# Attention values in fp32r: value rows as weights, split probabilities moving, both branches in one sum

### What is the reference?

```python
p = masked_softmax(s, m)                       # per branch: exp(s - max) / max(sum, 1e-20)
o_sel = einsum('bhgqm,bhqmd->bhgqd', p, vg)    # selected branch
o_win = einsum('bhgcqk,bckhd->bcqhgd', p_w, vwin)   # window branch
gates = sigmoid(gate_logits)
o_attn = gates[..., 0:1] * o_cmp + gates[..., 1:2] * o_sel + gates[..., 2:3] * o_win
```

### What was edited?

The values, high and low fp32r part side by side (128 keys by 64 + 64 columns), become the weights; the transposed probabilities, split into fp32r parts of two steps each (256 columns), move. GpSimd multiplies a row of probabilities by gate / row sum ahead of the transposes, so that both branches go into one PSUM sum. The high part of the transposes is evicted by ScalarE, the low part by VectorE, at every step. The sum comes out transposed; ScalarE copies it to SBUF, TensorE turns it back, and VectorE adds the halves from the high and low values. For t > 0 the order of the steps is pair of heads, branch, head. The scores run four steps ahead instead of two.

```diff
-STEPS = [(t, h, b) for t in range(NT) for h in range(NH) for b in range(NB)]
+STEPS = [(0, h, b) for h in range(NH) for b in range(NB)]
+STEPS += [(t, 2 * i + e, b) for t in range(1, NT) for i in range(NH // 2) for b in range(NB) for e in range(2)]
-LEAD = 2
+LEAD = 4
+BACK = 1
+PB = 4
...
+            for v, (t, h, b) in enumerate(STEPS):
+                p = p_sb[:, v % PB, 0:P * (t + 1)]
+                if v % 2 == 0:
+                    c = coef[:, t, h:STEPS[v + 1][1] + 1, b:STEPS[v + 1][2] + 1]
+                    pool.wait_ge(coef_made, v // 2 + 1)
+                    pool.tensor_scalar(c, c, 1e20, None, ALU.min).then_inc(coef_bound, 1)
+                    pool.wait_ge(coef_bound, v // 2 + 1)
+                pool.tensor_scalar(p, p, coef[:, t, h, b:b + 1], glog[:, t, 3 * h + 1 + b:3 * h + 2 + b], ALU.mult, ALU.mult
+                                   ).then_inc(p_scaled, 1)
...
-                act.activation(v_sb[:, t, :, :], src[:, :, 1, :], ACT.Copy, scale=r).then_inc(out_evac, 1)
+                act.activation(v_raw[:, t, :, :, 0, :], src[:, :, 1, :].rearrange("p b (g d) -> p b g d", g=NKV),
+                               ACT.Copy, scale=r).then_inc(out_evac, 1)
+            def v_round():
+                act.wait_ge(out_evac, OUT["out", "B", NT - 1] + 1)
+                act.activation(v_sb[:, :, :, :, 1, :].rearrange("p t b g d -> p (t b g) d"),
+                               v_raw[:, :, :, :, 0, :].rearrange("p t b g d -> p (t b g) d"), ACT.Copy).then_inc(v_hi, 1)
...
-            def pt(v):
+            def pt_high(v):
                 n = P * (STEPS[v][0] + 1)
                 act.wait_ge(pt_done, v + 1)
-                if v >= 3:
-                    act.wait_ge(pv_done, v - 2)
-                act.activation(pt_sb[:, v % 3, 0:n], ps[:, 4 + v % 2, 0:n], ACT.Copy).then_inc(pt_evac[1], 1)
+                if v >= PAIRED:
+                    act.wait_ge(pv_done, max(2, batch(v) - 1) if batch(v) > 5 else 2)
+                act.activation(p_parts(v, 0), ps[:, 4 + v % 2, 0:n].rearrange("p (k s) -> p k s", s=P), ACT.Copy
+                               ).then_inc(pt_hi, 1)
+            def ot_keep(i):
+                act.wait_ge(pv_done, batch(4 * i + 3) + 1)
+                if i >= 2:
+                    act.wait_ge(back_done, i - 1)
+                act.activation(ot_sb[:, i % 2, :, :], ps[:, 6, i % 2 * 256:i % 2 * 256 + 256].rearrange(
+                    "p (e s) -> p e s", e=2), ACT.Copy).then_inc(ot_evac, 1)
...
-            def pt(v):
+            def pt_low(v):
                 n = P * (STEPS[v][0] + 1)
-                dve.wait_ge(pt_done, v + 1)
-                if v >= 3:
-                    dve.wait_ge(pv_done, v - 2)
-                dve.tensor_copy(pt_sb[:, v % 3, 0:n], ps[:, 4 + v % 2, 0:n]).then_inc(pt_evac[0], 1)
+                dve.wait_ge(pt_hi, v + 1)
+                dve.tensor_tensor(p_parts(v, 1), ps[:, 4 + v % 2, 0:n].rearrange("p (k s) -> p k s", s=P),
+                                  p_parts(v, 0).bitcast(F32), ALU.subtract).then_inc(pt_lo, 1)
-            def coefs(t, q):
-                hs = slice(4 * q, 4 * q + 4)
-                c = coef[:, t, hs, :]
-                dve.wait_ge(p_done, 16 * t + 8 * q + 8)
-                olink(dve.tensor_scalar(c, psum_p[:, t, hs, :], 1e-20, None, ALU.max))
-                olink(dve.reciprocal(c, c))
-                olink(dve.tensor_tensor(c, c, gates[:, t, hs, 1:3], ALU.mult))
+            def coefs(j):
+                (t, h, b), (_, h2, b2) = STEPS[2 * j], STEPS[2 * j + 1]
+                hs = slice(h, h2 + 1)
+                dve.wait_ge(p_done, 2 * j + 2)
+                dve.reciprocal(coef[:, t, hs, b:b2 + 1], psum_p[:, t, hs, b:b2 + 1]).then_inc(coef_made, 1)
             def combine(t, q):
-                cols = slice(256 * q, 256 * q + 256)
+                i = 2 * t + q
+                o = o_sb[:, t, 256 * q:256 * q + 256].rearrange("p (h d) -> p h d", d=HD)
+                src = ps[:, 7, :].rearrange("p (h e d) -> p h e d", e=2, d=HD)
                 dve.wait_ge(co_done[t // 2], t % 2 + 1)
-                dve.wait_ge(pv_done, 16 * t + 8 * q + 8)
-                olink(dve.tensor_tensor(tmp[:, :, cols].rearrange("p b (h d) -> p b h d", h=4),
-                                        ps[:, 6 + q, :].rearrange("p (b h d) -> p b h d", b=NB, h=4),
-                                        bc(coef[:, t, 4 * q:4 * q + 4, :].rearrange("p h b -> p b h").unsqueeze(3),
-                                           [P, NB, 4, HD]), ALU.mult))
-                olink(dve.tensor_tensor(tmp[:, 0, cols], tmp[:, 0, cols], tmp[:, 1, cols], ALU.add))
-                dve.tensor_tensor(o_sb[:, t, cols], o_sb[:, t, cols], tmp[:, 0, cols], ALU.add).then_inc(o_evac, 1)
+                dve.wait_ge(back_done, 2 * i + 2)
+                dve.tensor_tensor(o, o, src[:, :, 0, :], ALU.add).then_inc(o_step, 1)
+                dve.wait_ge(o_step, i + 1)
+                dve.tensor_tensor(o, o, src[:, :, 1, :], ALU.add).then_inc(o_evac, 1)
...
             def probs_t(v):
-                pe.wait_ge(p_done, v + 1)
+                pe.wait_ge(p_scaled, v + 1)
                 if v >= 2:
-                    pe.wait_ge(pt_evac[v % 2], v // 2)
+                    pe.wait_ge(pt_lo, v - 1)
...
             def values(v):
                 t, h, b = STEPS[v]
-                pe.wait_ge(pt_evac[v % 2], v // 2 + 1)
-                if v in (0, 8):
-                    wait_free(pe, LAST_FILL[2 + h // 4])
-                if h % 4 == 0 and b == 0 and t > 0:
-                    pe.wait_ge(o_step, 5 * (2 * (t - 1) + h // 4) + 4)
-                g, c = h // GQA, (b * 4 + h % 4) * HD
-                for k in range(t + 1):
-                    mm = pe.matmul(ps[:, 6 + h // 4, c:c + HD], pt_sb[:, v % 3, k * P:k * P + P],
-                                   v_sb[:, k, b, g * HD:g * HD + HD], start=k == 0, stop=k == t)
+                i, g = 4 * t + h // 2, h // GQA
+                if v % (2 if t else 4) != (1 if t else 3):
+                    return
+                if v == 3:
+                    pe.wait_ge(v_lo, 1)
+                    wait_free(pe, LAST_FILL[2])
+                pe.wait_ge(pt_lo, v + 1)
+                if i >= 2:
+                    pe.wait_ge(ot_evac, i - 1)
+                out = ps[:, 6, i % 2 * 256:i % 2 * 256 + 256]
+                tiles = [(b, k, k) for k in range(t + 1)] if t else [(c, 0, h // 2) for c in range(NB)]
+                for c, k, slot in tiles:
+                    for part in range(2):
+                        mm = pe.matmul(out, v_sb[:, k, c, g, :, :].rearrange("p e d -> p (e d)"),
+                                       pt_sb[c][:, part, slot, :, :].rearrange("p e s -> p (e s)"),
+                                       start=c + k + part == 0, stop=c == NB - 1 and k == t and part == 1)
                 mm.then_inc(pv_done, 1)
+            def turn_back(i):
+                pe.wait_ge(ot_evac, i + 1)
+                if i == 0:
+                    wait_free(pe, LAST_FILL[3])
+                elif i % 2 == 0:
+                    pe.wait_ge(o_evac, i // 2)
+                for e in range(2):
+                    c = i % 2 * 256 + e * P
+                    mm = pe.transpose(ps[:, 7, c:c + P], ot_sb[:, i % 2, e, :], ident[:, :])
+                mm.then_inc(back_done, 1)
```

More of the change, by code:

```diff
@@ L189, in s_before, with batch @@
     return max((u for u in range(v) if s_no(u) == s_no(v) - SBANKS), default=None)
+def batch(v):
+    return v // 4 if v < PAIRED else 4 + (v - PAIRED) // 2
 JB = 3
@@ L268, in hybrid_block @@
         gkc_sb = sb("gkc_sb", [P, 2])
-        glog = sb("glog", [P, NT, 3 * NH])
+        o_ones = area(P * 4)
+        ones = at("ones", [P, P], F32, o_ones)
+        glog = at("glog", [P, NT, 3 * NH], F32, o_ones)
         ssq = sb("ssq", [P, len(NORMS)])
         rstd = sb("rstd", [P, len(NORMS)])
-        hss = sb("hss", [P, 3, NT, NG])
-        hrs = sb("hrs", [P, 3, NT, NG])
+        o_hss, o_hrs = area(3 * NT * NG * 4), area(3 * NT * NG * 4)
+        hss = at("hss", [P, 3, NT, NG], F32, o_hss)
+        hrs = at("hrs", [P, 3, NT, NG], F32, o_hrs)
         ksum = sb("ksum", [P, 2])
[L275 to L278, removed]
+        psum_p = at("psum_p", [P, NT, NH, NB], F32, o_hss)
+        coef = at("coef", [P, NT, NH, NB], F32, o_hrs)
+        cmx = at("cmx", [P, NT * NH], F32, o_hss + NT * NH * NB * 4)
+        ccf = at("ccf", [P, NT * NH], F32, o_hrs + NT * NH * NB * 4)
         nr2 = sb("nr2", [P, 2])
+        nmax = sb("nmax", [P, NV])
+        pe_sb = sb("pe_sb", [P, 2, 16])
         o_wh, o_wl = area(HL * UW * 4, like=o_raw), area(HL * UW * 4)
@@ L289, in hybrid_block @@
         top[0] = o_r
-        nmax = sb("nmax", [P, NV])
         kT = sb("kT", [P, NB, NKV, 2, SEQ], F32R)
@@ L297, in hybrid_block @@
         qcT = at("qcT", [P, NH // 2, SEQ], F32, o_qcT)
-        v_sb = sb("v_sb", [P, NT, NB, NKV * HD])
+        o_v = area(NT * NB * NKV * 2 * HD * 4)
```

(94 more changed lines are left out.)

### Where does the old version spend its time?

The page is one execution under the profiler, slowest core; times in us unless marked ns, Lnnn a source line. Parts: engine busy times, 40 slices in busy tenths (PEclk is TensorE's granted clock), DMA queues, the critical chain, the costliest instruction groups (busy, mean ns, idle before and its releaser), DMA issues.

```text
span 589.6 us, 9285 instructions
## 1 busy us (share of the span) xinstructions
PE 579.4 (98%) x3561; PEld 510.8 (87%) x3561; DVE 434.5 (74%) x692; ACT 350.9 (60%) x605; POOL 76.0 (13%) x102
## 2 busy tenths in 40 slices
PE   8999999999999999999999999999999999999997
PEld 7777777888799788898999999999998888888886
DVE  3799881686678677757967675557699996898674
ACT  6866552638465657546673387743597556555551
POOL 0560000000000000000320202211023123020200
PEclk9999999999999999999999999999999999999999
DMA  8933247251213011001997857997889989977862
GB/s 304 340 100 121 95 142 257 100 209 43 68 40 109 1 36 37 2 1 42 190 198 216 164 194 159 190 197 170 205 137 188 211 165 206 238 147 237 171 203 108
DMA packets 25165, 87.57 MB, mean 149 GB/s; under 512 B 3025, under 2 KB 3313, under 8 KB 25121
## 3 DMA queue, kind: packets, MB, share of 16 engines
q0 software_dynamic: 9856, 35.38, 32.5%
q1 hardware_dynamic: 15120, 51.59, 25.3%
q10 hardware_dynamic: 144, 0.00, 0.0%
HBM read 84.87 MB, written 2.10 MB: 147 GB/s over the span
## 4 chain that ended last, share of the span: by engine, by line
PE 85%; DVE 5%; DMA 3%; issue 2%; ACT 2%; POOL 2%; SPq 1%; DVEq 0%; ACTq 0%
PE ps L411 24%; PE ps L413 23%; PE ps L412 23%; PE ps L2018 4%; PE ps L2006 2%; DMA xT<-in_xt 2%; PE ps L1968 1%; PE ps L1877 1%; PE ps L1969 1%; DMA pe_sb<-in_cmp_pe 1%; POOL rope_k L579 1%; PE ps L1734 1%; PE ps L1840 1%; PE ps L1949 1%; PE ps L1929 1%
## 5 line engine op out<-in xcount | busy, mean ns | idle before, releaser
L984 ACT ACTIVATE w_hi_sb<-raw 128x1024 fp32r<-128x1024 f32 x112 | 118.6, 1060 | 114.8 <-PE ps L413 93.7
L1511 DVE TENSOR_TENSOR w_lo_sb<-raw,w_hi_sb 128x1024 fp32r<-128x1024 f32 x112 | 136.8, 1222 | 65.5 <-ACT w_hi_sb L984 65.3
L628 POOL DMA_DIRECT2D raw<-in_w_ff x64 | 55.2, 863 | 384.1 <-DVE w_lo_sb L1511 359.7
L411 PE MATMUL ps<-w_hi_sb,a_hi 128*128 128x512 f32 x224 | 87.1, 389 | 0.0
L412 PE MATMUL ps<-w_lo_sb,a_hi 128*128 128x512 f32 x224 | 87.1, 389 | 0.0
L413 PE MATMUL ps<-w_hi_sb,a_lo 128*128 128x512 f32 x224 | 87.1, 389 | 0.0
L411 PE MATMUL ps<-w_hi_sb,ht_hi 128*128 128x512 f32 x192 | 81.7, 426 | 0.9 <-DVE w_lo_sb L1136 0.4
L411 PE MATMUL ps<-ht_hi,w_hi_sb 128*128 128x256 f32 (+1 forms) x272 | 79.1, 291 | 0.0
L413 PE MATMUL ps<-ht_hi,w_lo_sb 128*128 128x256 f32 (+1 forms) x272 | 78.8, 290 | 0.0
L412 PE MATMUL ps<-ht_lo,w_hi_sb 128*128 128x256 f32 (+1 forms) x272 | 78.7, 289 | 0.0
L413 PE MATMUL ps<-w_hi_sb,ht_lo 128*128 128x512 f32 x192 | 75.3, 392 | 0.0
(11 more groups left out here) (233 smaller groups left out, 1094.4 us busy)
## 6 DMA issues: line engine op xcount, KB each, us to landing
raw<-in_w_ff POOLq DMA_DIRECT2D x64, 512.0 KB, 6.2
raw<-in_w_ff SPq DMA_DIRECT2D x48, 512.0 KB, 4.2
raw<-in_w SPq DMA_DIRECT2D x23, 512.0 KB, 4.3
xs<-in_x SPq DMA_DIRECT2D x8, 512.0 KB, 7.6
raw<-in_cmp_w SPq DMA_DIRECT2D x8, 512.0 KB, 4.6
xT<-in_xt SPq DMA_DIRECT2D x3, 512.0 KB, 9.1
raw<-in_w_c SPq DMA_DIRECT2D x4, 304.0 KB, 3.0
out_y<-xs SPq DMA_DIRECT2D x2, 512.0 KB, 3.6
```

Source lines behind the costliest of these rows:

```text
L411: pe.matmul(out, l_hi, r_hi, start=start, stop=False)
L628: pool.dma_start(raw[:, n % RAW, :], (w_ff1, w_ff2)[stage - 1][k, q], accum_op=ALU.add, max_dma_last_dim=8192).then_inc(raw_added[n % RAW] ...
L984: act.activation(w_hi_sb[:, FS[j], :], raw[:, j, :], ACT.Copy).then_inc(w_hi, 1)
L1511: dve.tensor_tensor(w_lo_sb[:, FS[j], :], raw[:, j, :], w_hi_sb[:, FS[j], :].bitcast(F32), ALU.subtract).then_inc(w_lo, 1)
```

### How long did it take before?

| what | value |
|---|---|
| time, median of 3 runs | 592.18 us (591.4 to 592.53) |
| the profiled execution | 591.32 us, span 589.6 us |
| PE (TensorE matmul) busy | 579.4 us, 98% |
| PEld (weight load, overlaps PE) busy | 510.8 us, 87% |
| DVE (VectorE) busy | 434.5 us, 74% |
| ACT (ScalarE) busy | 350.9 us, 60% |
| POOL (GpSimd) busy | 76.0 us, 13% |
| values products (line L2018), first to last start | 144.8 to 259.8 us, 320 matmul instructions |
| granted TensorE clock | 1.0 over the whole span |

### Faster or slower?

Change in run time: +9.5%.

The changed kernel takes 648.36 us (median of 4 runs, 646.89 to 650.14) against 592.32 us, a ratio of 1.0955 with a 95% interval of 1.0935 to 1.0976: 56 us slower, where 584.5 us was forecast.

The account below looks back on a forecast made before the run. TensorE was taken to bound the attention stretch, busy 113.3 of 116.0 us. From 592.2 us, 11.7 saved on TensorE and 4 given back for waits and the values' split made 584.5 us, range 578.5 to 592.5.

Parts of the forecast that it names:

- VectorE waits in order for ScalarE at nearly every step: In the attention stage, TensorE would now and then wait for the low part before refilling the bank: 3 to 4 us.
- VectorE gets about 11 us more work: In attention, 32 further reads, 32 reciprocals and two short additions, less the replaced operations: 11 us more, 93 of about 104.
- TensorE gets 11.7 us shorter: In attention, f32 values products (32.4 us) give way to 160 matmuls (18.9 us) and 16 transposes back (1.8 us).
- All of it on the path: The whole 11.7 us TensorE saving in attention was claimed to shorten the kernel's time.
- The rival, GpSimd at 3.4 us for a step of 512 columns: GpSimd's row scaling takes about 137 us over 64 steps and bounds the stage; time near 613 us; given little chance.
- The half microsecond for the values' split ahead of the stage: Splitting the values into high and low parts before the attention stage was claimed to cost about half a microsecond.

### Why was the prediction wrong?

The main cause: VectorE and ScalarE were made to take turns. The change has ScalarE evict the high part of every step's transposes from PSUM, and VectorE then write the low part, which is the bank minus the high part. ScalarE did the exp of step s + 4, which waits for VectorE's row maximum, ahead of the high part of step s; VectorE did that maximum ahead of the low part of step s, which waits for ScalarE. So once a step maximum, exp, high part and low part followed each other. VectorE waited 66.6 us for the high part and ScalarE 61.5 us for the maximum; both were busy at once for only 18.9 us, and their 180 us of work filled a stretch of 175 us that had been 118 us long. With those two operations swapped on ScalarE and nothing else altered, the kernel took 603.4 us instead of 648.4, and both were busy at once for 61.2 us. With the split eviction alone put into the kernel before, it took 658.4 us instead of 592.3.

Point by point:

- VectorE waits in order for ScalarE at nearly every step, and for that TensorE pays 3 to 4 us: this is the step that failed. In place of these 4 us the kernel lost about 67 us (648.4 against the 592.2 - 11.7 = 580.5 us that the saving would have left). The wait was seen, but priced as an accident of TensorE's, and the path was not followed on: behind the low part stands the next maximum, behind that the exp, behind that the next high part. TensorE's own wait for the low part was 8.1 us; the two engines' waits for each other were 128 us. From rows of before the turn could have been added up: at 512 columns 0.70 us for the maximum and 0.14 for its result, 0.69 for the exp and 0.19 for its sum, 0.59 for a copy on ScalarE, 0.69 on VectorE: 3.0 us, while the steps at that tile took 2.28 us on average. Records overlap a little (2.69 us from one exp at 295.41 us to the next), but it is above 2.28. The bare turn says that there is a loss and not how large: it gives about 6 us at this tile, where the fifteen steps lost 22 (2.28 to 3.73 us each). The rest is, as far as the chain of waits shows, other work of both engines that falls into the turn (a split of weights of 1.13 us between a low part and the next maximum); the sum of their busy times, 180 us, is nearer to the 175 us that the stage took.
- VectorE gets about 11 us more work: its busy time in the stage went from 83.4 to 91.8 us, 8.4 us. Good enough. What was not asked is ScalarE's: from 71.0 to 88.5 us.
- TensorE gets 11.7 us shorter: in the run with the order mended and the low part left out, which keeps all of TensorE's work, it was busy for 104.3 us instead of 114.9, 10.6 us. The size was nearly right, with one miscount inside: the sums turned back are 32 transposes, not 16, which is 1.8 us more, so that the saving at the prediction's own prices is 10.0 us, not 11.7.
- "All of it on the path": true of the kernel before (TensorE busy 114.9 of 118 us), not of the one after. With the order mended TensorE was busy for 108.6 us of 128, and the kernel still stood 1.85% above the one before. The low parts hold it: without them it took 587.8 us, 0.64% below the kernel before. That is all that came back of the saving.
- The rival, GpSimd at 3.4 us for a step of 512 columns: it took 0.77 us. Leaving the scaling out changed nothing: 647.3 us against 648.4, and 603.5 against 603.4 with the order mended. The rival had the right side and the wrong engine.
- The half microsecond for the values' split ahead of the stage: it does not show as a fixed cost. The first transposes of probabilities started at 143.1 us before, at 144.2 us in the changed kernel, and between 143.1 and 144.4 us in the six profiled runs that have the split. The first values product comes later still (151.3 against 144.8 us), as it takes four steps at once; what the stage makes of that was not tested.
- TensorE's clock was left out of the prediction. In the stage the granted clock was 0.84, part of it at 1.2 GHz; with the order mended it was 0.97. So the slow clock is a consequence of the waits and nearly went away with them. How many of the 45 us are its share was not separated, but the same 658 matmuls kept TensorE busy for 128.2 us and then for 108.6 us, so by an estimate from these rows it is at most some 20 us. The clock stood at 1.00 up to 287.8 us and at 0.50 from 287.9 us, after TensorE had stood since 285.5 us. The Trainium skill, "TensorE: Matmul & The Clock Gate", section "HAM oscillation — how this bites in real kernels", describes a kernel whose TensorE falls back to the slow clock at its waits for data, again and again; this trace agrees, as the clock fell while TensorE waited here.

That VectorE and ScalarE never step over a blocked instruction is what closes the loop: VectorE stood for 20.4 us ahead of the 16 low parts of 512 columns, and did not take the next maximum first in any of them. The Trainium skill, "PSUM — Partial Sum Buffer", section "Engine vs sequencer instructions", says the same of ScalarE, VectorE and GpSimd: strict FIFO queues. The high part and the low part of one step are one after the other by their data. The Trainium skill, "PSUM — Partial Sum Buffer", section "PSUM bank collisions raise a hardware error", has two engines forbidden to access one bank and quadrant at once, reads included; by that rule, too, the two reads of the bank could not overlap. No run here shows a collision.

### What carries over to other kernels?

When a change lets one in-order engine wait for another at every step, write down both instruction orders and follow the waits until they come back to the first engine. The sum around that loop, divided by the steps it spans, is a floor for the step, and whatever else the two engines do may fall into the loop and lengthen it. By this account a longer lead of the pipeline does not help, since the order and not the data makes the loop; that was not tested by itself, but the loss came with a lead of two steps (66 us) and with one of four (56 us). In a trace the sign is two engines whose waits for each other both grow and whose busy times add up to about the length of the stretch. The cheapest cure here was the order: put the operation whose input is already there ahead of the one that waits. And a busy share well under 100% is no proof that the engines that feed TensorE have the room: with the order mended neither was above 71% of the stretch, and TensorE still stood for 19 of 128 us.

### What did the runs show of the hardware?

GpSimd's product of a tile in SBUF with two per-row scalars took 448, 556, 663 and 771 ns for 128, 256, 384 and 512 columns, 0.84 ns for each further column, against 1.72 us for a product of two tiles with 256 columns in the kernel before (1.45 us in the changed one). A high part written as fp32r took ScalarE as long as a plain copy (590 and 591 ns at 512 columns). 160 fp32r products with 256 moving columns replaced 160 f32 products (320 instructions) with 64 moving columns, and at full clock one took 0.119 us (eight from 263.19 to 264.14 us in the run with the order mended) against 0.202 us.
